# 24 products of an output projection moved across a block boundary, with one weight load ahead of it, in an eight-core decoder step

### What does this kernel compute?

```python
def even_mixer(h, w_in, w_out, sb_bias, lb, hgrn_g, S0, k_past, v_past, q_start):
    ...
    o_a, S_new = hgrn2(...)
    o_a = o_a * lax.rsqrt(jnp.mean(o_a * o_a, axis=-1, keepdims=True) + EPS) * hgrn_g
    o_a = o_a.reshape(B, T, HG_V) * jax.nn.silu(g_a)
    ...
    o_b = stick_breaking(q_b, k_all, v_all, sb_bias, q_start).reshape(B, T, SB_W)
    out = jnp.concatenate([o_a, o_b], axis=-1) @ w_out
    return out, S_new, k_b, v_b

    # in run(), for each of the two layers
    m, ... = even_mixer(...)
    x = x + g1 * rms_norm(m, norm_g[l, 1])
    h = rms_norm(x, norm_g[l, 2]) * (1 + sc2) + sh2
    x = x + g2 * rms_norm(mlp(h, mlp_w1[l], mlp_w2[l]), norm_g[l, 3])
```

### What does the change do?

24 of the 64 products of layer 0's output projection (output tiles 0 to 3, input tiles 0 to 5) are issued at the end of the first block, after the last attention step's outputs, into the same four PSUM banks that the second block goes on with; the second block adds only input tiles 6 and 7 for these four output tiles. VectorE copies the sample's columns of tiles 4 to 7 ahead of its wait for the recurrence's normalisation, and signals both with a new semaphore. The first block's DMA queue issues the load of ("ada", 1, 7) behind the store of the recurrence's state; this chunk takes a slot of the ring of three, and the fourth slot is first used for ("ada", 1, 8). For this the state products now also carry a `release`.

```diff
+OUT_LATE, OUT_STARTS = (6, 7), (0, 0, 4, 4)
...
-        s_Sn = sem("state_out")
+        s_Sn, s_mixed = sem("state_out"), sem("mixed_heads_out")
...
             core.stream.load(sp, ("even_out", 1))
             sp.wait_ge(s_Sn, 2)
             sp.dma_start(core.outs["hgrn_p"], S[:, 1]).then_inc(core.s_stored, 16)
+            core.stream.load(sp, ("ada", 1, 7))
             sp.wait_ge(core.s_stored, 16 * 5)
...
                 for h in range(HGH):
                     m = pe.matmul(PS[:, STATE, h * P:(h + 1) * P], nk[:, i % 3, h * P:(h + 1) * P],
                                   IT[:, j % 2, h * P:(h + 1) * P], start=(i == 0 and h == 0), stop=(i == NPRE - 1), skip_group_check=True)
+                    if h == 0:
+                        core.stream.release(m)
                 m.then_inc(s_st, 1)
...
+            def out_products(units, some):
+
+                pe.wait_ge(s_w, STEPS - 1)
+                pe.wait_ge(s_kept, 1)
+                w = core.stream.take(pe, ("even_out", 0))
+                for u in units:
+                    for k in some:
+                        pe.wait_ge(s_mixed, 1 if u > 1 and k > 3 else 2)
+                        m = pe.matmul(PS[:, u, 0:W], w[:, k * HALF + u * P:k * HALF + (u + 1) * P], core.M[:, k, :],
+                                      start=(k == OUT_STARTS[u]), stop=False)
+                        core.stream.release(m)
...
             outputs(STEPS - 1)
+            out_products((2, 3), (4, 5))
+            out_products((2, 3, 0, 1), (0, 1, 2, 3))
+            out_products((0, 1), (4, 5))
...
                 if m == 14:
+                    dve.wait_ge(s_oT, 1)
+                    for b in range(2):
+                        r = SBD * b
+                        turned = PS[r:r + SBD, ring_bank["sample", 0], 2 * P:3 * P].rearrange("p (i c) -> p i c", c=QUAD)
+                        q = dve.tensor_copy(core.M[r:r + SBD, 4:KT, PW:W], turned[:, :, TQ * b:TQ * (b + 1)])
+                    q.then_inc(s_mixed, 1)
                     dve.wait_ge(s_rt, 1)
                     mine.step(dve.tensor_tensor(O, O, rs, ALU.mult))
                     mine.wait()
                     for h in range(HGH):
-                        dve.scalar_tensor_tensor(out=core.M[:, h, :], in0=O[:, h, :], scalar=vec(core, "hgrn_g", h, h + 1),
-                                                 in1=G[:, h, :], op0=ALU.mult, op1=ALU.mult)
-                    dve.wait_ge(s_oT, 1)
-                    for b in range(2):
-                        r = SBD * b
-                        turned = PS[r:r + SBD, ring_bank["sample", 0], 2 * P:3 * P].rearrange("p (i c) -> p i c", c=QUAD)
-                        dve.tensor_copy(core.M[r:r + SBD, 4:KT, PW:W], turned[:, :, TQ * b:TQ * (b + 1)])
+                        q = dve.scalar_tensor_tensor(out=core.M[:, h, :], in0=O[:, h, :], scalar=vec(core, "hgrn_g", h, h + 1),
+                                                     in1=G[:, h, :], op0=ALU.mult, op1=ALU.mult)
+                    q.then_inc(s_mixed, 1)
...
             for k, (a, b) in enumerate(pairs):
+                if not last and n < BANKS and k not in OUT_LATE:
+                    continue
...
-        core.stream = Stream(nc, top, weight_uses(ins), ("ada", 1, 7))
+        core.stream = Stream(nc, top, weight_uses(ins), ("ada", 1, 8))
```

### Where does the old version spend its time?

The page is one execution under the profiler, slowest core; times in us unless marked ns, Lnnn a source line. Parts: engine busy times, 40 slices in busy tenths (PEclk is TensorE's granted clock), DMA queues, the critical chain, the costliest instruction groups (busy, mean ns, idle before and its releaser), DMA issues. The chain is left out here.

```text
span 819.9 us, 11095 instructions; the slowest of 8 cores (809.1 to 819.9 us)
## 1 busy us (share of the span) xinstructions
PE 763.1 (93%) x4652; PEld 573.9 (70%) x4652; DVE 278.6 (34%) x665; ACT 219.0 (27%) x494; POOL 31.8 (4%) x46
## 2 busy tenths in 40 slices
PE   3589999999999999899977999999998989999996
PEld 2076545655337644444555899999997988999995
DVE  2167503520000255356564531101115967111001
ACT  3046211110011454355343332211004234111111
POOL 0000000000003000300000000000000340000000
PEclk9589999999999999999996999999999999999998
DMA  8999567525657900302001899665665296999730
GB/s 263 334 316 310 201 245 274 211 88 166 261 209 233 295 12 0 103 1 102 1 14 44 287 317 319 258 229 212 245 253 216 104 191 229 319 346 345 272 156 28
DMA packets 19346, 164.23 MB, mean 200 GB/s; under 512 B 5592, under 2 KB 7384, under 8 KB 9952
## 3 DMA queue, kind: packets, MB, share of 16 engines
q1 hardware_dynamic: 17008, 158.88, 56.4%
q0 software_dynamic: 1280, 4.20, 1.8%
q10 hardware_dynamic: 1008, 0.44, 0.2%
HBM read 161.69 MB, written 1.82 MB: 199 GB/s over the span
## 5 line engine op out<-in xcount | busy, mean ns | idle before, releaser
L572 PE MATMUL PS<-weights,even_h_old 128*128 128x512 f32 x288 | 131.0, 601 | 0.8 <-ACT even_i_old L1026 0.8
L1546 PE MATMUL PS<-trunks_h,weights 128*128 128x166 f32 (+1 forms) x752 | 100.1, 293 | 0.0
L1546 PE MATMUL PS<-trunks_hidden,weights 128*128 128x166 f32 (+1 forms) x768 | 99.7, 291 | 0.0
L1546 PEld LDWEIGHTS PS<-trunks_hidden,weights 128*128 128x128 f32 x768 | 99.1, 190 | 0.0
L1546 PEld LDWEIGHTS PS<-trunks_h,weights 128*128 128x128 f32 x752 | 98.7, 190 | 0.0
L572 PEld LDWEIGHTS PS<-weights,even_h_old 128*128 128x128 f32 x288 | 53.4, 191 | 64.2 <-issue 61.4
L574 PE MATMUL PS<-even_h_new,weights 128*128 128x166 f32 (+1 forms) x320 | 60.8, 351 | 4.1 <-ACT even_h_new L889 2.1
L574 PEld LDWEIGHTS PS<-even_h_new,weights 128*128 128x128 f32 x320 | 53.8, 199 | 12.5 <-issue 5.6
L238 PE MATMUL PS<-weights,c_silu 128*24 128x512 f32 x352 | 47.3, 659 | 11.7 <-DMA weights<-in_ada 11.7
L1708 DVE TENSOR_TENSOR trunks_hidden<-trunks_hidden 128x166 f32<-128x166 f32 (+1 forms) x64 | 20.0, 316 | 105.9 <-ACT trunks_hidden L1610 105.9
L1604 ACT ACTIVATE trunks_terms<-PS 128x166 f32<-128x166 f32 (+1 forms) x32 | 9.5, 298 | 140.3 <-PE PS L1546 139.7
(11 more groups left out here) (297 smaller groups left out, 882.0 us busy)
## 6 DMA issues: line engine op xcount, KB each, us to landing
weights<-in_w SPq DMA_DIRECT2D x24, 2048.0 KB, 9.3
weights<-in_ada SPq DMA_DIRECT2D x22, 2048.0 KB, 8.3
weights<-in_even_in SPq DMA_DIRECT2D x9, 2048.0 KB, 11.2
trunks_weights_more<-in_w SPq DMA_DIRECT2D x8, 2048.0 KB, 9.7
weights<-in_even_out SPq DMA_DIRECT2D x2, 2048.0 KB, 9.3
trunks_weights_more<-in_ada SPq DMA_DIRECT2D x2, 2048.0 KB, 13.3
weights<-in_odd_in SPq DMA_DIRECT2D x2, 2048.0 KB, 9.0
weights<-in_odd_out SPq DMA_DIRECT2D x2, 2048.0 KB, 10.0
```

The source lines that it names most:

```text
L572: m = pe.matmul(bank, a(k), w[:, k * HALF:(k + 1) * HALF], start=(k == 0), stop=(k == KT - 1))
L1546: m = pe.matmul(PS[:, n % BANKS, 0:N], a, b, start=(k == 0), stop=(k == len(pairs) - 1))
```

### How fast was the old version?

| | |
|---|---|
| time, median of 3 runs | 828.62 us (822.24 to 841.08) |
| the profiled execution's own time | 821.72 us |
| its span on the slowest core (core 5) | 819.9 us |
| spans of the eight cores | 809.1 to 819.9 us |
| TensorE matmul busy | 763.1 us, 93% of the span |
| weight load / VectorE / ScalarE busy | 574 / 279 / 219 us |
| DMA, mean over the span | 200 GB/s, 164.23 MB |

### What was predicted before the run?

TensorE was taken to bound the kernel, first through the attention pipeline's tail and the block boundary, then by running without a break. Terms 1.0 + 1.3 + 0.3 = 2.6 us took 828.6 to 826.0 us, range 818 to 832 us.

### Did it help?

The kernel now needs 1.6% more time.

| | before | changed |
|---|---|---|
| median of 5 runs | 824.19 us (821.35 to 841.08) | 837.28 us (836.07 to 881.23) |
| profiled execution: its time, span of the slowest core | 821.72, 819.9 us (core 5) | 836.07, 834.3 us (core 5) |
| TensorE matmul busy on that core | 763.1 us | 784.9 us |

The ratio is 1.0156, with a 95% interval of 1.0093 to 1.022: slower, and the interval does not settle whether by more than 2%. Such ratios leave disturbed executions out by their times, but here all five executions of the changed kernel had the same disturbance, so this ratio compares disturbed executions with undisturbed ones.

What follows compares the result with a forecast made beforehand.

Steps and rivals of the forecast that it cites:

- The boundary: Between the last attention outputs and the projection, moved products cover VectorE's two copies: 1.0 of 2.6 us gained.
- The clock: Behind the boundary on core 5, work without the 2.6 us hole restores full speed sooner: 1.3 us gained.
- The strongest way to be slower: The boundary's 1.6 us hole drops the clock again, costing 2.7 us against 1.0 gained: about 830.3 us.
- The load: One 2 MB chunk loads before the boundary; core 0's 2.27 us MLP weight wait goes, 0.3 us for the slowest core.
- The sum and its range: Whole kernel: 2.6 us gained, 828.6 to 826.0 us, 0.3% faster; range 818 to 832 us; chance of within 2% 0.95.

### Why was the prediction wrong?

**The main cause of the measured outcome.** In the traced execution of the changed kernel TensorE of cores 4 and 5 ran for 159 us at a granted clock of 0.81, between half and full clock (1.2 and 2.4 GHz), the only two levels in the trace of the kernel before. It began at 446 us, on core 5 4.4 us into the second block, and ended at 605 us, within layer 0's MLP. The other four executions have no trace, but the same mean clock on these two cores, 0.939 to 0.945, and the same spans, 833.3 to 835.6 us. The unbroken piece of 960 MLP instructions took 158.06 us on core 5 instead of 135.68, and the whole way behind the boundary 383.9 us instead of the 356.8 us of core 6 beside it, at full clock there: 27 us. The metric takes the slowest core, so the kernel took 837.28 us instead of 824.19. Not all of the 27 us shows in the time: 3.5 us were saved at the boundary, and in the trace core 5 came to the boundary 9.2 us sooner than in the trace before, mostly by waits in code that the edit does not touch, which come and go from execution to execution. In a later set, in the nine of ten executions where no core had so low a mean clock, the same kernel took 819.19 us against 821.39, ratio 0.997.

**Is it the change's doing?** Partly. Call an execution caught when a pair of neighbouring cores has a mean clock of 0.95 or less. The kernel before has such executions too (14 of 52), and on one chip the changed kernel had one in ten, no more than the kernel before beside it (4 of 19). But on a second chip it had eight of eight against 7 of 17, on a third five of seven against 2 of 11, and in the first measurement five of five against 1 of 5. So they were more frequent with the change on three of four occasions; chance alone would give such counts once in 26 times, once in 42 and once in 168. With only the products moved it was five of eight on that third chip, with only the load moved four of seven; these counts are too small to say which half does it. It does not take the full clock with which the changed kernel enters the second block: with a hole of 6.6 us put there, the clock fell first and 0.81 came in four of four. A hole alone does not do it either: the kernel before with one of 6.4 to 7.2 us had it in two of ten. But the moved products and the hole together had it in four of four on the chip where the moved products without the hole had it in one of ten. What in the changed kernel invites it stays open. Untested is also whether it hangs on how closely the cores of a die run through the MLP together, as no edit moved one core against another, and on what the chip did just before.

**Step by step.**

- *The boundary: the copies are covered, the barrier stays, 1.0 us.* Right. The hole is 1.53 us instead of 2.6, and the 64 products with the hole take 20.0 us at full clock instead of 21.2, which is 1.2 us.
- *The clock: half of 2.7 us comes back, 1.3 us.* Right in direction and too small for the cores that were not caught. Core 6 ran the whole projection at full clock, 20.0 us against 23.6 on the slowest core before, 3.5 us in all with the first term, so 2.3 us are the clock's. But this term had only the two levels of 1.2 and 2.4 GHz in view. This is the step that failed: the sum had no term for a third level, and the two cores that set the time were granted 0.81 for 159 us, which cost 27 us. The kernel's own spread, 822.24 to 841.08 us, had an execution 2% above the others that called for such a term, and the range, said to be mostly that spread, stopped at 832.
- *The strongest way to be slower: the hole between two runs of products drops the clock a second time, 830.3 us.* This did not come. The clock stayed at 1.00 through the 1.53 us hole on all eight cores of the trace. The loss came from a lower clock, but from another level, and ten times as large (27 us against 2.7).
- *The load: core 0's wait of 2.27 us for the first MLP weights goes, 0.3 us on the slowest core.* Wrong in kind. Five of eight cores now wait for these weights, 0.9 to 2.9 us, where two did, 2.3 and 3.6 us. TensorE gets to the MLP 7 to 8 us earlier in the block, and the early load brings the weights forward by just about that. The early load is not a gain beside the products but their condition: with the products moved and the load left in the second block TensorE waited 3.2 us for an ada chunk and 3.1 us for the MLP's, the clock fell to half, and the kernel took 829.08 us, ratio 1.0071, where the whole change on the same chip took 819.76. With the load moved alone it took 820.7 and 821.1 us where no core was caught, against 821.4.
- *The sum and its range.* 826.0 from 828.6 is a ratio of 0.997, and 0.997 was measured on one chip where the clock held; on another it was 1.0013 with an interval of 0.996 to 1.0066. The agreement is in part luck: the boundary gave 3.5 us and not 2.3, and some of it was given back in the new wait, where the prediction had a gain of 0.3. The range of 818 to 832 us left out the level at which the changed kernel in fact ran in 19 of its 30 executions over all sets, 834.6 us and more.

The profile of the changed kernel agrees in part with the Trainium skill, "TensorE: Matmul & The Clock Gate", Part 1, which describes a peak-current limit that sets 13/16 of the clock, 0.8125, and holds it while the load lasts. The level fits, 0.81 here. The holding fits in part: the stretch lasted 159 us, but ended 26 us before the last MLP product of core 5, whose own TensorE was busy without a break on both sides of it. Core 6 of the same die went from its MLP to the next ada chunk at 604.35 us of its own span, and core 5 was back at 1.00 at 605 us of its own; as each core counts from its own first instruction, this hints at a link and does not show one. The Trainium skill has the whole die go down together; here cores 4 and 5 went while cores 6 and 7 of their die were granted 1.00 over the same MLP, and in the traced execution of the kernel before all eight cores ran it at 1.00. The measurement decides: in this case it is often a single pair that is caught, sometimes all four cores of a die, and in most executions of the kernel before (38 of 52) none.

### What carries over to other kernels?

Look at the granted clock of every core, and at every execution, before any account of a small change in time: here 27 us on two cores of eight hid a gain of 2 us, and the trace of the kernel before, in an execution without it, had no line that told of it. When a run's own spread shows an execution 2% up, give that level a share of the range, and expect that a change can meet it more often than the kernel before, as here. Compare the two traces up to the place of the change as well: here the slowest core came there 9.2 us sooner in one than in the other, mostly for reasons that the edit does not touch. When work is moved ahead of a boundary, move the loads that follow it as well, since what TensorE saves it may otherwise spend on waiting, and then at half clock: without the early load the moved products cost 0.7% instead of gaining 0.3%.

### What did the runs show of the hardware?

- A third level of the granted clock, 0.81, on two cores that form a pair. In the changed kernel's trace it began at 446 us and lasted 159 us on cores 4 and 5 both; in the trace with the hole it lasted 162 us on cores 4 and 5 (from 455 us) and 159 us on cores 2 and 3 (from 464 us). Each time it ended while TensorE was still in the MLP without a break, 19 to 26 us before the last MLP product; this MLP's unbroken 960 instructions took 158 to 160 us on core 5 in both, and 135.7 us at full clock.
- At 0.81 the same 64 MLP instructions take 11.07 us, at 1.00 they take 9.21.
- Chips differ. The same program was caught in one of ten executions on one chip and in eight of eight on another; on a third chip it was mostly cores 2 and 3, in the first measurement always cores 4 and 5. The chip with one of ten is not immune: the changed kernel with a hole was caught there in four of four.
- Above one caught stretch there are worse ones: single executions of 920 to 955 us, of the kernel before as well, in which all four cores of one die had a mean clock of 0.80 to 0.87. None of them has a trace.
